# Out projection in slices of 512, 384 and 256 tokens instead of 512, 512 and 128

## The edit

The slices become 512, 384 and 256 tokens. The norm, router products, turn of the scores and first half rows of the second slice run among the units of the third; the first slice's logits, scores and half rows stand one or more units later in the second. Four row buffers replace two, each with its own semaphore. The first expert's weights are requested after the seventh row store instead of the fourth. The scores of all chunks are taken by one sigmoid. VectorE waits for the stores from row buffers 2 and 3 before it writes one routing table over them.

```diff
--- before.py
+++ after.py
@@ -153,9 +153,9 @@
     return after
 
 VISITS_AFTER = visits_after()
-SLICES = [(640, 512), (128, 512), (0, 128)]
+SLICES = [(640, 512), (256, 384), (0, 256)]
 CHUNK_AT = [t0 + P * c for t0, w in SLICES for c in range(w // P)]
-HALF0 = [0, 8, 16]
+HALF0 = [0, 8, 14]
 ADA = 12
 ROUTE_MASK, ROUTE_NBLK, ROUTE_POS, ROUTE_E0, ROUTE_OJ, ROUTE_IDS, ROUTE_IDX, ROUTE_TAB, ROUTE_DST = range(1, 10)
 TURN_GATE, TURN_RANK, TURN_COUNT, TURN_START, TURN_POST, TURN_IDS, TURN_IDT = range(1, 8)
@@ -344,7 +344,7 @@
         y_st = sem("y_st"); y_in = sem("y_in")
        
         m_route = sem("m_route"); m_turn = sem("m_turn")
-        m_ht = sem("m_ht"); m_htok = sem("m_htok"); m_hst = [sem("m_hst%d" % i) for i in range(2)];
+        m_ht = sem("m_ht"); m_htok = sem("m_htok"); m_hst = [sem("m_hst%d" % i) for i in range(4)];
         m_or = sem("m_or");
         e_wg, e_wu, e_wd = [[sem("e_w%s%d" % (w, i)) for i in range(2)] for w in "gud"]; e_x = [sem("e_x%d" % i) for i in range(2)]
         e_xt = sem("e_xt"); e_xc = sem("e_xc"); e_g = sem("e_g"); e_u = sem("e_u"); e_sg = sem("e_sg"); e_hid = sem("e_hid")
@@ -512,7 +512,7 @@
         cmpA, cmpB = rows[:, 0:576], rows[:, 576:1152]
         within, new_expert, tot_to, rank_at = c_("level", 0, P), c_("level", 128, 144), c_("level", 272, 144), c_("level", 416, 144)
         nblk, nblk_to = c_("level", 560, NE), c_("level", 576, NE)
-        htok = [cut(17408, D), cut(18432, D)]
+        htok = [cut(17408 + D * i, D) for i in range(4)]
 
         INT = mybir.dt.int32
         w12 = hist[:, 0:18].rearrange("p (k c) -> p k c", k=2)
@@ -1124,8 +1124,8 @@
                 sp.dma_start(A[name], t[:, :]).then_inc(s_out, 16)
             for c, t0 in enumerate(CHUNK_AT):
                 sp.wait_ge(m_htok, 2 * c + 2)
-                sp.dma_start(h_rows[t0:t0 + P, :], htok[c % 2]).then_inc(m_hst[c % 2], 16)
-                if c == 3:
+                sp.dma_start(h_rows[t0:t0 + P, :], htok[c % 4]).then_inc(m_hst[c % 4], 16)
+                if c == 6:
                     sp.wait_ge(o_fill, 3 * KD)
                     for at, done in ((0, e_wg), (4096, e_wu)):
                         for q in range(2):
@@ -1696,7 +1696,7 @@
             def slice_scores(i):
 
                 pe.wait_ge(o_lgc, i + 1)
-                n, at = ((112, 128), (112, 0), (16, 256))[i]
+                n, at = ((112, 160), (80, 64), (48, 0))[i]
                 nc.tensor.transpose(bank(7)[:, at:at + n], olg[0:n, 0:P], ident[0:n, 0:n]).then_inc(m_r, 1)
 
             def half_rows(i, h):
@@ -1715,27 +1715,31 @@
                 out_unit(1, m)
                 if m == 1:
                     slice_norm(0)
-                if m == 4:
+                if m == 5:
                     slice_logits(0)
-                if m == 5:
+                if m == 6:
                     slice_scores(0)
-                for h in {5: (0,), 6: (1, 2), 7: (3, 4)}.get(m, ()):
+                for h in {6: (0,), 7: (1, 2)}.get(m, ()):
                     half_rows(0, h)
             for m in range(KD):
                 out_unit(2, m)
                 if m == 1:
                     slice_norm(1)
-                if 2 <= m < 5:
+                if m < 5:
                     half_rows(0, m + 3)
+                if m == 5:
+                    slice_logits(1)
+                if m == 6:
+                    slice_scores(1)
+                for h in {6: (0,), 7: (1, 2)}.get(m, ()):
+                    half_rows(1, h)
+            half_rows(1, 3)
             slice_norm(2)
-            slice_logits(1)
-            slice_scores(1)
-            half_rows(1, 0)
+            for h in (4, 5):
+                half_rows(1, h)
             slice_logits(2)
             slice_scores(2)
-            for h in range(1, 8):
-                half_rows(1, h)
-            for h in range(2):
+            for h in range(4):
                 half_rows(2, h)
             pe.wait_ge(m_htok, 2 * NT - 1)
             nc.tensor.transpose(bank(5)[0:72, 0:P], mod_g, ident).then_inc(m_turn, 1)
@@ -2203,52 +2207,54 @@
                 act.wait_ge(o_lg, i + 1)
                 if i:
                     act.wait_ge(m_r, i)
-                n = 112 if i < 2 else 16
+                n = (112, 80, 48)[i]
                 nc.scalar.activation(olg[0:n, 0:P], bank(4)[0:n, 0:P], ACT.Copy).then_inc(o_lgc, 1)
 
             def act_half(i, h):
                 u = HALF0[i] + h
                 c = u // 2
                 act.wait_ge(m_ht, u + 1)
-                if c >= 2:
-                    act.wait_ge(m_hst[c % 2], 16 * (c // 2))
-                nc.scalar.activation(htok[c % 2][:, 512 * (h % 2):512 * (h % 2 + 1)], bank(5 + u % 2), ACT.Copy).then_inc(m_htok, 1)
+                if c >= 4:
+                    act.wait_ge(m_hst[c % 4], 16 * (c // 4))
+                nc.scalar.activation(htok[c % 4][:, 512 * (h % 2):512 * (h % 2 + 1)], bank(5 + u % 2), ACT.Copy).then_inc(m_htok, 1)
 
             act_squares(0, 0, KD)
             act_squares(1, 0, 2)
             act_slice_root(0)
             act_shift(0, 0, KD)
-            act_squares(1, 2, 5)
+            act_squares(1, 2, 6)
             act_logits(0)
-            act_squares(1, 5, 6)
+            act_squares(1, 6, 7)
             act_half(0, 0)
-            act_squares(1, 6, 7)
+            act_squares(1, 7, KD)
             act_half(0, 1)
             act_half(0, 2)
-            act_squares(1, 7, KD)
+            act_squares(2, 0, 1)
             act_half(0, 3)
+            act_squares(2, 1, 2)
             act_half(0, 4)
-            act_squares(2, 0, 2)
             act_slice_root(1)
             for m in range(2, KD):
                 act_squares(2, m, m + 1)
                 if m < 5:
                     act_half(0, m + 3)
-                if 3 <= m < 7:
-                    act_shift(1, 2 * (m - 3), 2 * (m - 2))
+                if 2 <= m < 6:
+                    act_shift(1, 2 * (m - 2), 2 * (m - 1))
+                if m == 6:
+                    act_logits(1)
+                    act_half(1, 0)
+            act_half(1, 1)
+            act_half(1, 2)
+            act_half(1, 3)
             act_slice_root(2)
             nc.scalar.activation(fss[:, 0:1], c_("eps"), ACT.Sigmoid)
-            act_logits(1)
+            act_half(1, 4)
+            act_half(1, 5)
             act_shift(2, 0, KD)
-            act_half(1, 0)
             act_logits(2)
             act.wait_ge(m_r, 3)
-            nc.scalar.activation(scores[:, 16:144].rearrange("p (s j e) -> p s j e", s=2, j=4),
-                                 bank(7)[:, 0:256].rearrange("p (s j e) -> p s j e", s=2, j=4)[:, :, :, 0:16], ACT.Sigmoid)
-            nc.scalar.activation(scores[:, 0:16], bank(7)[:, 256:272], ACT.Sigmoid).then_inc(m_sc, 1)
-            for h in range(1, 8):
-                act_half(1, h)
-            for h in range(2):
+            nc.scalar.activation(hd(scores, 9), hd(bank(7)[:, 0:288], 9)[:, :, 0:16], ACT.Sigmoid).then_inc(m_sc, 1)
+            for h in range(4):
                 act_half(2, h)
             act.wait_ge(m_turn, TURN_GATE)
             nc.scalar.activation(gate_t, bank(5)[0:72, 0:P], ACT.Copy).then_inc(m_htok, 1)
@@ -2461,8 +2467,8 @@
                 pool.wait_ge(g_sg, b + 1)
                 g, sig = block_gated(b), gsig[b % 4]
                 G.then(add(g[:, :, NQ4:NH], g[:, :, NQ4:NH], sig[:, :, NQ4:NH], ALU.mult))
-            pool.wait_ge(m_hst[0], 16 * 5)
-            pool.wait_ge(m_hst[1], 16 * 4)
+            for i in range(4):
+                pool.wait_ge(m_hst[i], 16 * (3 if i == 0 else 2))
             pool.wait_ge(m_route, ROUTE_IDX)
 
             def sample_rows(s):
@@ -3106,6 +3112,8 @@
             V.then(tt(a4[:, 1], a4[:, 1], over(rtmp[:, 0:NT], NGB), ALU.mult), m_route)
             V.then(stt(out=posf, in0=slot_h, scalar=float(P), in1=slot_r, op0=ALU.mult, op1=ALU.add))
             V.then(ts(slot_s, slot_r, 64.0, None, ALU.subtract))
+            for i in (2, 3):
+                dve.wait_ge(m_hst[i], 32)
             for k in range(2):
                 h = slice(NT * k, NT * (k + 1))
                 tt(at_r[:, h, 0:64], by(c_("block", 0, 64), NT), over(slot_r[:, h], 64), ALU.is_equal)
```

## The program it belongs to

```python
    out = jnp.sum(gates * branches, axis=2) @ P['w_out']
    ...
    x = x + g_m * mix
    h = _rmsnorm(x, P['norm_moe_w']) * (1.0 + sc_f) + sh_f
    f = _grouped_moe(h.reshape(bsz * L, D_MODEL), router_w, router_bias, ...)
    ...
    scores = jax.nn.sigmoid(h.astype(f32) @ router_w.astype(f32))
    sel = (scores + router_bias.astype(f32)).reshape(T, N_EXPERT_GROUPS, EXPERTS_PER_GROUP)
    grp_score = jnp.sum(lax.top_k(sel, TOP_K)[0], axis=-1)
    g_idx = jnp.argmax(grp_score, axis=-1)
```

## Where the time went without the edit

| | before |
|---|---|
| median of 3 runs | 2503.99 us |
| profiled execution, its own time | 2504.66 us |
| its span | 2502.9 us |
| TensorE (PE) busy | 2352.6 us, 94% |
| VectorE (DVE) busy | 1280.8 us, 51% |
| ScalarE (ACT) busy | 816.6 us, 33% |
| GpSimd (POOL) busy | 894.3 us, 36% |
| L1672, out projection, matmuls | x384, 126.0 us busy |
| L1672, first and last start | 1728.8 and 1860.3 us |
| mean granted TensorE clock | 0.984 of full speed |

### Profiler output for the unedited kernel

The page is one execution under the profiler, slowest core; times in us unless marked ns, Lnnn a source line. Parts: engine busy times, 40 slices in busy tenths (PEclk is TensorE's granted clock), DMA queues, the critical chain, the costliest instruction groups (busy, mean ns, idle before and its releaser), DMA issues.

```text
span 2502.9 us, 42315 instructions
## 1 busy us (share of the span) xinstructions
PE 2352.6 (94%) x16568; PEld 1601.0 (64%) x16568; DVE 1280.8 (51%) x2068; ACT 816.6 (33%) x1598; POOL 894.3 (36%) x816
## 2 busy tenths in 40 slices
PE   6999999999999999999899999999997999989994
PEld 3555787777677777776677767776464444444543
DVE  5336565665435656787859945896343111101115
ACT  3132233232223233325368732221133222222224
POOL 0001343443666645766855545662000000000003
PEclk9999999999999999999999999999998999999997
DMA  8241111112211212431111143444027466767436
GB/s 336 79 157 68 46 56 51 53 56 89 92 34 61 98 44 82 134 121 34 74 44 39 49 175 115 152 144 146 0 112 303 173 237 255 305 254 275 156 129 236
DMA packets 83546, 316.84 MB, mean 127 GB/s; under 512 B 10444, under 2 KB 37652, under 8 KB 59540
## 3 DMA queue, kind: packets, MB, share of 16 engines
q1 hardware_dynamic: 71252, 280.57, 30.9%
q0 software_dynamic: 8928, 22.03, 2.5%
q10 hardware_dynamic: 3168, 11.54, 1.1%
HBM read 711.76 MB, written 63.71 MB: 310 GB/s over the span
## 4 chain that ended last, share of the span: by engine, by line
PE 76%; DVE 8%; DMA 6%; ACT 4%; issue 3%; POOL 2%; SPq 0%; DVEq 0%; ACTq 0%; POOLq 0%
PE psum L836 24%; PE psum L1830 11%; PE psum L724 9%; PE psum L612 8%; PE psum L1801 5%; PE psum L1672 5%; DMA arena<-in_moe 3%; PE psum L1399 2%; DMA arena<-in_ada 1%; ACT arena L2155 1%; PE psum L1786 1%; PE psum L1287 1%; PE psum L1261 1%; PE psum L636 1%; PE psum L1614 1%
## 5 line engine op out<-in xcount | busy, mean ns | idle before, releaser
L836 PE MATMUL psum<-arena 128*128 128x288 f32 x3360 | 863.2, 410 | 20.2 <-POOL arena L2341 6.6
L836 PEld LDWEIGHTS psum<-arena 128*128 128x128 f32 x3360 | 623.1, 191 | 202.3 <-issue 19.9
L1830 PE MATMUL psum<-arena 128*32 128x256 f32 x5632 | 326.2, 383 | 18.9 <-DMA arena<-in_moe 17.8
L1830 PEld LDWEIGHTS psum<-arena 128*32 128x32 f32 x5632 | 178.8, 111 | 163.6 <-issue 40.5
L3151 DVE TENSOR_TENSOR arena<-arena,psum 128x256 f32<-128x256 f32 x44 | 18.5, 421 | 429.4 <-PE psum L1830 429.4
L724 PE MATMUL psum<-arena 128*128 128x288 f32 x896 | 217.4, 406 | 0.0
L612 PE MATMUL psum<-arena 128*128 128x384 f32 x624 | 209.0, 494 | 2.9 <-issue 2.9
L724 PEld LDWEIGHTS psum<-arena 128*128 128x128 f32 x896 | 170.2, 190 | 47.2
L2471 POOL DMA_INDIRECT y_raw<-arena,small x22 | 22.5, 1022 | 474.6 <-PE psum L1786 398.8
L2354 POOL TENSOR_TENSOR arena<-arena,cst 128x288 f32<-128x288 f32 (+1 forms) x204 | 179.5, 882 | 29.9 <-ACT arena L930 9.6
L612 PEld LDWEIGHTS psum<-arena 128*128 128x128 f32 x624 | 118.5, 192 | 89.9 <-issue 13.1
(11 more groups left out here) (610 smaller groups left out, 3410.3 us busy)
## 6 DMA issues: line engine op xcount, KB each, us to landing
arena<-in_moe SPq DMA_DIRECT2D x532, 1024.0 KB
arena<-in_gate SPq DMA_DIRECT2D x28, 1024.0 KB, 5.3
arena<-in_ada SPq DMA_DIRECT2D x12, 2048.0 KB, 9.7
gate_raw<-arena SPq DMA_DIRECT2D x128, 144.0 KB, 1.8
arena<-gate_raw SPq DMA_DIRECT2D x32, 576.0 KB, 3.9
y_rows<-arena ACTq DMA_DIRECT2D x22, 512.0 KB, 3.4
arena<-in_br SPq DMA_DIRECT2D x8, 1024.0 KB, 6.0
y_save<-arena SPq DMA_DIRECT2D x3, 2304.0 KB, 9.2
```

Source lines behind the costliest of these rows:

```text
L836: last = nc.tensor.matmul(bank(6 + i % 2)[:, 0:NQ4], w[:, k, :], x[:, k, :], start=(k == 0), stop=(k == 3))
L1830: last = nc.tensor.matmul(bank(w)[o:o + 32, 0:256], x[:, a:a + 32], wset[i][:, 4096 * w + 512 * k + 256 * h:4096 * w + 512 * k + 256 * (h ...
```

## A guess before measuring

TensorE was taken to set the pace around the change. Moved work +2.3, waits +2.8 and +1.4, wider last slice +0.4, shorter row queue -0.7 gave +6.2 us, so 2510 us; range 2503 to 2516 us.

## Measured

About level: a run takes 0.32% more time than it did.

| | before | after |
|---|---|---|
| median | 2505.17 us (10 runs) | 2512.89 us (10 runs) |
| ratio | 1 | 1.0032, interval 1.0020 to 1.0043 |
| span of the profiled execution | 2502.9 us | 2515.2 us |
| first out projection matmul | 1728.8 | 1728.6 |
| last unit ends | 1860.6 | 1869.8 |

The changed kernel is 0.32% slower, about 8 us of 2505 (5 to 11 by the interval). In the two profiles the out projection starts at the same time, within 0.2 us. From the start of its first matmul to the end of its last unit it takes 141.2 us instead of 131.8. The first routing sum and the first gather follow 9.5 and 9.3 us late.

A forecast was written before the change was run, and what follows sets the result against it.

The forecast's parts named there:

- Units of 5.2 and 3.45 us: Out projection on TensorE: estimated times for units of 384 and 256 tokens; slices two and three together fall to about 68.9 us.
- the wider last slice would cost 0.4 us behind the last unit: Last unit's end to first routing sum: logits copy leaves, reciprocal, scalings and shifts twice as wide; 0.4 us longer than 13.3.
- Two waits, 2.8 and 1.4 us: TensorE stands after unit 5 before the second slice's products, 2.8 us, and after unit 6 before its scores' turn, 1.4 us.
- The moved work, 2.3 us: Second slice's router products (some 1.5 us) and three half rows (0.44 us each) between units make the last unit 2.3 us later.
- Gained 0.7 us: End of the queue of rows: picks ready at 1882.0, taken up by TensorE at 1882.73, so 0.7 us gained.
- The moved work was free before: Second slice's products and half rows ran while TensorE had to wait anyway; between units they cost it time, about 2.3 us.
- The strongest way to the other side: Both waits hidden by earlier scaling, shorter queue after the last unit keeps TensorE's clock up: about 2502 us; faster 0.05.
- The chances: For the whole kernel's time against before: faster 0.05, within 0.3% 0.65, slower 0.30.

## Review

### Why the prediction was right about the direction and near in size, and which steps missed

The prediction was that TensorE would stand twice between the units of the third slice, and that the kernel would be 6.2 us slower. It took 0.32% longer, about 8 us of 2505, and the main cause is this placement. The second slice's router products stand right behind unit 5 and the turn of its scores right behind unit 6, ahead of what they need from VectorE and ScalarE. With only these two moved one unit later the way from the first out projection matmul to the gather is 7.5 us shorter (182.4 to 174.9 us) and the kernel takes 1.0002 of the time before, where the change as made takes 1.0032.

- **Units of 5.2 and 3.45 us.** 5.16 and 3.46. The forecast had slices two and three together fall from 69.3 to 68.9 us; its own rounded units add up to 69.2, the measured ones to 69.0. With the new sizes, but the second slice's products and half rows back behind the last unit, the last unit came 0.5 us earlier than before the change and the time stayed where it was (0.9999). That the wider last slice would cost 0.4 us behind the last unit held too: 13.65 us against 13.3.
- **Two waits, 2.8 and 1.4 us.** 2.96 and 1.17 us, through the chain that was named: residual, square sum, scaling, shift; then residual and copy.
- **The missed step: everything around the waits was taken at full speed.** The forecast had the last unit 6.5 us later (2.3 for the moved work, 2.8 and 1.4 for the waits); measured were 9.4. The first wait left TensorE at half its clock (0.50 of full speed from 1855 to 1860), so that the products took 3.61 us and the next unit 4.81. With the waits filled with products that nobody reads, and nothing else changed, they took 1.94 and 3.66, and the last unit came 2.9 us earlier.
- **The moved work, 2.3 us: near in sum, wrong in its parts.** The kernel with the filled waits had its last unit 6.5 us later than before the change (138.3 less 131.8), just the forecast, but by luck: its errors went against each other. The products were put at 1.5 us for three chunks, in proportion to 1.87 us for four; without a wait before them they took 1.86. The turn of the scores, 0.29 us, was not counted. And three half rows of 0.44 us each were counted ahead of the last unit's end, where the program has only one; the other two stand behind unit 7, the last. The chunks' products run side by side, and one chunk less saves nothing. The Trainium skill, page "TensorEngine Tiling (Array Packing)", section "Tiling Modes", has the array with 32 columns a tile as four independent tiles that can work in parallel, and these products are laid out in such strips of 32. The trace agrees: 48 instructions in 1.86 us beside 64 in 1.87.
- **Gained 0.7 us, as the half rows no longer stand ahead of the routing products.** It was 1.1 us at VectorE's scan behind the first of these products and 0.2 at the gather. The forecast had the picks ready at 1882.0, the end of the VectorE operation on L3062. But TensorE waits for an earlier one, on L3060, which ended at 1881.39. In the changed kernel TensorE stood 5.05 us for the same operation and then worked through the first routing products at half its clock (a group of four transposes 1.12 us instead of 0.66), and the small products that VectorE waits for stand behind such groups.
- **The moved work was free before.** That this step costs was foreseen. With the waits gone 2.0 us remain from the first matmul to the gather: about 1.9 for the products and 0.6 for the one half row that stand ahead of the last unit, less the 0.5 that the new sizes save. Before the change TensorE stood anyway behind the last unit, 3.29 us ahead of the norm and 1.03 us for the last shift, and the products and half rows lay partly in the time in which VectorE and ScalarE worked for it.
- **The strongest way to the other side.** The forecast named a time of 2502 us if the two waits were hidden and the shorter queue of rows kept TensorE's clock up. Neither came: the waits were there, and without the rows TensorE stood 5.05 us and worked through the first routing products at 0.50 of full speed, where the stretch with these products (1885 to 1890) has 1.00 in the kernel before.
- **The chances.** Most was put on a time within 0.3%. The measured 0.32% lies at that edge, and its interval, 0.20 to 0.43%, holds both sides. Without the 2.9 us that the clock took it would be about 0.2%; the kernel with the filled waits took 1.0012 of the time before, interval 0.9995 to 1.0029.

### What to carry to other kernels

When work is moved between the steps of a busy engine, look up which result of the step just before it reaches the work through the other engines, and put it at least one step behind that: one unit (3.46 us) was enough here to hide a chain of 2.96 us. Price a wait of TensorE by its length and by the slow work that can follow it: the wait of 2.96 us cost 2.9 us more, while the one of 1.17 us behind the next unit left the clock at 1.00. Work that already lies in a wait gains nothing by being moved out of it, unless it is itself what ends the wait.

### What the runs showed of the hardware

- A single wait of 2.96 us in a stage that had been busy without a gap was enough for half the clock; with unrelated matmuls in that time the clock stayed at 1.00. The wait of 1.17 us that followed one unit later left it at 1.00 (from 1865 to 1870).
- The clock did not fall at the same point of two such waits. In the changed kernel it fell at about 1855, a microsecond before the work resumed. In the kernel before, TensorE stood 3.29 us until 1863.91 behind the last unit, still had 1.00 while it worked from 1864 to 1865, and 0.50 from 1866 to 1872.
- Products with 16 columns of the stationary operand and 128 of the moving one, spread over the chunks' separate strips of the array, take as long for three strips as for four at full clock (48 instructions in 1.86 us, 64 in 1.87), and as long for two as for three at half clock (32 in 3.62 us, 48 in 3.61, both in the changed kernel). One strip, 16 instructions, took 3.20 us in the kernel before, at half clock for all but its last microsecond.
